# Latent attention on eight cores: the product with the diagonals of 1/sum moves behind the next head's large scores

## The edit

PE multiplies ones with the diagonals of head k-2 in step k, behind the large scores of head k, where it did so for head k-1 at the end of step k. ACT's copy of the product stands at the begin of its step k for head k-2, where it stood at the end of its step for head k-1. No operation is added or removed.

```diff
             for k in range(HEADS + 2):
                 if made(k - 2):
+                    act.wait_ge(turned, (k - 2) * TURNS + INV + 1)
+                    at_least(act, y_made, k - 3)
+                    nc.scalar.activation(shares[rows_of(k - 2), :, :], ps_t[0:HD, INV % 2, 0:2, :], ACT.Copy).then_inc(shares_made, 1)
                     act.wait_ge(pv_done, (k - 1) * UNITS)
                     at_least(act, y_sum_made, k - 2)
                     nc.scalar.activation(y_low[:, :, :, :], ps_y[HD:P, :, :, :], ACT.Copy).then_inc(y_low_made, 1)
...
                     exponential(k, w_b[:, k % 2, :], ps_s[:, B, :], 2, b_bias, b_exp)
-                if made(k - 1):
-                    act.wait_ge(turned, (k - 1) * TURNS + INV + 1)
-                    at_least(act, y_made, k - 2)
-                    nc.scalar.activation(shares[rows_of(k - 1), :, :], ps_t[0:HD, INV % 2, 0:2, :], ACT.Copy).then_inc(shares_made, 1)
...
                         mm = product(ps_s[:, j, :], k, P, P, j, True)
                     mm.then_inc(a_done, 1)
                 if made(k - 2):
+                    pe.wait_ge(diagonal_made, k - 1)
+                    slot_free(k - 2, INV)
+                    for tile in range(2):
+                        mm = pe.matmul(ps_t[0:HD, INV % 2, tile, :], R["ones"][:, 0:HD], diagonal[:, tile, :], start=True, stop=True)
+                    mm.then_inc(turned, 1)
                     values(k - 2, B)
                     values(k - 2, X)
...
                     turn(k - 1, X)
                     values(k - 1, A2)
-                    pe.wait_ge(diagonal_made, k)
-                    slot_free(k - 1, INV)
-                    for tile in range(2):
-                        mm = pe.matmul(ps_t[0:HD, INV % 2, tile, :], R["ones"][:, 0:HD], diagonal[:, tile, :], start=True, stop=True)
-                    mm.then_inc(turned, 1)
```

## The program it belongs to

```python
def mla_block(qn_blk, qr_blk, kn_pre, kr_pre, v_pre, q_start):
    scores = (jnp.einsum('bqhd,bkhd->bhqk', qn_blk, kn_pre)
              + jnp.einsum('bqhr,bkr->bhqk', qr_blk, kr_pre)).astype(jnp.float32) * (MLA_QK_DIM ** -0.5)
    ...
    scores = jnp.where(allowed, scores, jnp.finfo(jnp.float32).min)
    p = jax.nn.softmax(scores, axis=-1)
    return jnp.einsum('bhqk,bkhd->bqhd', p.astype(v_pre.dtype), v_pre)
```

## The kernel as it stood

| | us |
|---|---|
| three runs, median (lowest to highest) | 917.47 (917.28 to 927.96) |
| profiled execution, its own time | 921.27 |
| its span, core 6 (the slowest; cores 907.0 to 919.7) | 919.7 |
| PE busy | 742.2 (81%) |
| DVE busy | 529.6 (58%) |
| ACT busy | 394.1 (43%) |
| POOL busy | 315.3 (34%) |

### Its profile

The page is one execution under the profiler, slowest core; times in us unless marked ns, Lnnn a source line. Parts: engine busy times, 40 slices in busy tenths (PEclk is TensorE's granted clock), DMA queues, the critical chain, the costliest instruction groups (busy, mean ns, idle before and its releaser), DMA issues. The chain is left out here.

```text
span 919.7 us, 13506 instructions; the slowest of 8 cores (907.0 to 919.7 us)
## 1 busy us (share of the span) xinstructions
PE 742.2 (81%) x4082; PEld 635.0 (69%) x4082; DVE 529.6 (58%) x810; ACT 394.1 (43%) x660; POOL 315.3 (34%) x214
## 2 busy tenths in 40 slices
PE   0478499999999997674687767888694999999992
PEld 0466378888887885574566555777673899999992
DVE  4954684776577464444599984666456262123326
ACT  3443143225225134343576644555533454445540
POOL 0534123014014015321496641222277473334420
PEclk9999799999999999787799989999886888889997
DMA  8945777469358376746898528340296445545601
GB/s 267 314 144 138 212 258 231 138 212 285 113 195 277 115 235 197 274 168 244 270 286 279 184 92 275 112 164 1 97 290 207 138 155 166 176 150 179 184 1 46
DMA packets 89367, 171.75 MB, mean 187 GB/s; under 512 B 4112, under 2 KB 55216, under 8 KB 86128
## 3 DMA queue, kind: packets, MB, share of 16 engines
q1 hardware_dynamic: 89296, 170.88, 58.2%
HBM read 129.71 MB, written 41.16 MB: 186 GB/s over the span
## 5 line engine op out<-in xcount | busy, mean ns | idle before, releaser
L1706 POOL TENSOR_TENSOR f_up_l<-f_up_raw,f_up_h 128x2048 fp32r<-128x2048 f32 x16 | 74.4, 4652 | 97.5 <-ACT f_up_h L1660 97.5
L1782 DVE TENSOR_TENSOR f_a_l<-f_act,f_a_h 128x256 fp32r<-128x256 f32 x32 | 25.7, 805 | 97.7 <-ACT f_a_h L1694 97.7
L105 PE MATMUL f_ps_u<-r_wk,f_up_h 128*128 128x256 f32 x256 | 76.1, 297 | 0.0
L107 PE MATMUL f_ps_u<-r_wk,f_up_h 128*128 128x256 f32 x256 | 76.1, 297 | 0.0
L106 PE MATMUL f_ps_u<-r_wk,f_up_l 128*128 128x256 f32 x256 | 76.1, 297 | 0.0
L1745 DVE TENSOR_TENSOR f_down_l<-r_down_raw,f_down_h 128x2048 fp32r<-128x2048 f32 x18 | 44.5, 2474 | 39.3 <-ACT f_down_h L1665 39.3
L105 PE MATMUL a_ps<-a_h_h,a_wk_h 128*128 128x512 f32 (+1 forms) x160 | 60.4, 378 | 6.4 <-POOL r_hq L710 4.1
L710 POOL TENSOR_TENSOR r_hq<-a_h_f,a_h_h 128x512 fp32r<-128x512 f32 (+1 forms) x32 | 36.4, 1149 | 78.2 <-ACT a_h_h L606 78.2
L710 POOL TENSOR_TENSOR k_lat_l<-a_h_f,k_lat_h 128x512 fp32r<-128x512 f32 (+1 forms) x11 | 12.2, 1135 | 143.8 <-ACT k_lat_h L606 143.8
L105 PE MATMUL a_ps<-k_wv_h,a_h_h 128*128 128x512 f32 (+1 forms) x144 | 57.4, 399 | 4.5 <-POOL k_wv_l L706 4.5
L106 PE MATMUL a_ps<-a_h_h,a_wk_l 128*128 128x512 f32 (+1 forms) x160 | 60.1, 376 | 0.0
(11 more groups left out here) (291 smaller groups left out, 2154.7 us busy)
## 6 DMA issues: line engine op xcount, KB each, us to landing
a_raw<-ada_later SPq DMA_DIRECT2D x32, 512.0 KB, 4.8
k_scratch<-k_keys SPq DMA_DIRECT2D x32, 512.0 KB, 3.9
v_scratch<-k_vals SPq DMA_DIRECT2D x32, 512.0 KB, 4.3
l_vpair<-v_scratch SPq DMA_DIRECT2D x8, 2048.0 KB, 10.7
f_up_raw<-w_up SPq DMA_DIRECT2D x16, 1024.0 KB, 6.4
r_down_raw<-w_down SPq DMA_DIRECT2D x16, 1024.0 KB, 5.0
a_x<-x SPq DMA_DIRECT2D x16, 512.0 KB, 8.0
b_ada<-ada_first SPq DMA_DIRECT2D x8, 1024.0 KB, 16.0
```

The lines of the kernel that those rows point to most:

```text
L105: pe.matmul(out, wh, xh, start=first, stop=False)
L107: return pe.matmul(out, wh, xl, start=False, stop=last)
L1706: nc.gpsimd.tensor_tensor(up_l[:, i % SLOTS, :, :], up_raw[:, i % SLOTS, :, :], up_h[:, i % SLOTS, :, :].bitcast(F32), ALU.subtract).then_ ...
L1782: nc.vector.tensor_tensor(a_l[:, f % 3, :], act2[:, f % 2, :], a_h[:, f % 3, :].bitcast(F32), ALU.subtract).then_inc(al_made, 1)
```

## Measured

Change in run time: -1.4%.

| | before, us | after, us |
|---|---|---|
| runs, median (lowest to highest) | 918.00 (917.28 to 927.96) | 908.13 (907.00 to 909.66) |
| profiled execution, its own time | 921.27 | 907.44 |
| its span, slowest core | 919.7 (core 6) | 905.9 (core 1) |

A fourth run of the kernel before, taken beside the new one, moved its median from 917.47 to 918.00. The ratio is 0.9864, 95% interval 0.9824 to 0.9905: faster, by 9.9 us by the medians, forecast 10.2. In some executions, of the kernel before and of two kernels of the experiments, some cores ran at a lower granted clock and the time was some per cent longer; the ratios leave these out.

The account below looks back on a forecast made before the run. PE was taken to bound the latent attention, with one idle hole per head; six heads times 1.7 us gives 10.2 us, so 917.5 - 10.2, or about 907.3 us, range 902 to 913.

Parts of the forecast that it names:

- the hole is what is gained: Latent attention, PE, one hole per head: large scores run in the 1.61 us idle time; a head gains 1.6 to 1.8 us.
- Six heads at 1.7 us, 10.2 in all: Latent attention: six heads gain 1.7 us each, 10.2 us; the weight queue gave 13.2 us over eight heads, 1.65 each.
- Six heads, not eight: Last two products of the latent attention: no large scores follow, the order stays the old one, so only six heads gain.
- what follows the stage moves up as a whole: Behind the latent attention: the stage ends in a barrier, so all that follows moves up by 10.2 us.
- the large exponentials hold the scores back by little: Start of the next large scores: the large exponentials, 0.5 us ahead of the last values, can delay them by little.
- ACT's copy keeps its place: ACT's order in the latent attention: the copy of the product stays behind the last exponential; no size given.
- the diagonals are what PE waits for: PE's product per head: idle 1.61 us until POOL finishes the second diagonal; after the change, diagonals ready some 0.7 us early.
- The clock as the way to a slower kernel: Eight slices near the end: denser PE work lowers TensorE's granted clock by a tenth, adding 18 us, about 925; slower: 0.02.
- the eight late slices: Slices near the end, 23 us each, granted TensorE clock 0.6 to 0.8, where a lower clock was feared.

## Looking back

### Why the prediction was right

The main cause of the measured gain: PE stood idle for 1.61 us in a head, because the product with the diagonals of 1/sum was next in its order and not yet allowed to run; the next head's large scores, which were ready, now run in that time. From one head's large minimum on DVE to the next (the distance below) it was 11.84 us before and 10.16 after, and over five heads PE's idle time fell from 8.47 to 0.44 us. Five heads gain 1.68 us each and the first, whose wait was 1.49 us, gains 1.53: 9.9 us in all, and the medians fell by 9.9 us, from 918.00 to 908.13.

- **That the hole is what is gained, and in proportion to what fills it: right.** With the product behind only the first of the three tiles of large scores, PE's wait was 0.91 us in place of 1.61, the distance 11.14 us, the time 914.30 us. With the product left out and the order of before, the distance was 9.42 us; with the product's own 0.65 us that is 10.07, and the changed kernel takes 10.16, so beside hole and product the order itself is worth 0.09 us at most.
- **Six heads at 1.7 us, 10.2 in all: right in the main.** The forecast drew its 1.65 us from the mean of eight waits of the weight queue, which are unequal: on core 6 before 1.66, then 1.78 or 1.79 five times, 1.91 and 0.67. The six heads gained 1.53 and five times 1.68 us.
- **Six heads, not eight: right.** The last two products have no large scores to run ahead of them; their waits stayed at 1.74 and 0.49 us. With DVE's reciprocal of the sums moved earlier in the changed kernel they fell to 1.01 and 0; its time, 907.06 us, is too near 908.13 to tell apart.
- **That what follows the stage moves up as a whole: right.** From the second large minimum to the last output of the stage the slowest cores took 9.92 us less, and the whole kernel 9.9.
- **That the large exponentials hold the scores back by little: right.** Their sum was there at 602.96 us, the scores began at 603.29, before PE's last values had ended (603.45).
- **That ACT's copy keeps its place: right.** ACT's row of instructions is the same before and after; the copy stands behind the last exponential and ahead of the copy of the output in both, so the edit there moves only the source line.
- **That the diagonals are what PE waits for: only half of it.** The product has a second condition: the PSUM slot that it shares with unit B (the scores of the first 128 tokens) must be emptied by DVE. In the kernel before, DVE did that 0.57 us ahead of the diagonals, so the trace put the whole wait down to POOL. With the reciprocal moved earlier in the kernel before, the diagonals were ready 1.07 us before PE came to the product, and PE still waited 1.01 us, for DVE; the distance was 11.21 us, 0.63 less, where the change gains 1.68, and the kernel took 912.05 us. The sum did not suffer, since the scores, 2.2 us of PE, outlast both waits: both had ended (604.24 and 604.81 us) when PE came to the product at 605.45.
- **The clock as the way to a slower kernel: it did not come.** In the stretch where PE became denser its granted clock was 1.00 before and after. In the eight late slices that the forecast feared for, the page reads 88688888 before and 89699999 after; the low digits before are those of core 6, at 0.85 from 655 to 905 us, where six other cores had 0.93 or 0.94.

The Trainium skill, Perfetto Trace Analysis, Optimization Strategy, says that consistent bubbles on the engine that should be saturated "can mean there isn't enough SBUF/PSUM for the next tile". This case agrees in part: with the diagonals made early, 1.01 us of the hole stayed until the product's PSUM slot was empty; no run here had more slots. The Trainium skill, PSUM — Partial Sum Buffer, Engine vs sequencer instructions, says that matrix products start and complete in program order. The trace agrees: the scores, ready at 604.41 us, began at 607.05 behind the waiting product, until the source put them ahead of it.

### What to carry to other kernels

Where an engine that runs in order waits once per round, look behind the wait for work that is already ready, and put it ahead: as far as it outlasts them, it hides every condition of the waiting instruction at once, while making one condition come sooner may only bring up the next one (here 0.63 us gained of 1.68). The gain here was the smaller of the hole and the work put into it (0.70 us with one tile of scores, 1.68 with three), times the rounds in which that work exists; count those rounds, here the last two had none. A wait in these profiles names the last of its releasers, so read the waits in the source before pricing its removal.
